# A four-layer diffusion trunk on eight cores: filter prologue woven into one stream, softmax divisors on ScalarE, attention work re-ordered, Hyena sums on VectorE

**Trace summary.** How to read it: one execution, slowest core, us unless ns; L and a number is a source line. 1 busy time by engine, 2 the same in 40 slices (tenths; PEclk the granted TensorE clock), 3 DMA queues, 4 the chain that set the end, 5 groups by cost and what they waited for, 6 DMA issues and landing times.

```text
span 4160.2 us, 51332 instructions; the slowest of 8 cores (4082.8 to 4160.2 us)
## 1 busy us (share of the span) xinstructions
PE 3341.5 (80%) x18244; PEld 1555.3 (37%) x18244; DVE 2162.1 (52%) x3422; ACT 1251.8 (30%) x1884; POOL 311.1 (7%) x407
## 2 busy tenths in 40 slices
PE   1578856877899966877899767778998888888996
PEld 1123323444344422323444322223444454554442
DVE  0354145445555634255555685545556455557558
ACT  2232122456211331334211435652113212104111
POOL 1000000000000000000000000000000131330000
PEclk8556877889789987988999988888999898999998
DMA  9312653110755362541855222007552211225211
GB/s 185 89 50 90 124 96 45 27 21 1 106 85 84 51 122 38 89 76 31 133 92 91 46 51 41 21 1 119 85 89 62 43 41 26 47 64 102 41 31 61
DMA packets 247388, 280.68 MB, mean 67 GB/s; under 512 B 14946, under 2 KB 223875, under 8 KB 247140
## 3 DMA queue, kind: packets, MB, share of 16 engines
q0 software_dynamic: 184880, 200.19, 31.4%
q1 hardware_dynamic: 62260, 77.22, 6.2%
HBM read 442.36 MB, written 26.28 MB: 113 GB/s over the span
## 4 chain that ended last, share of the span: by engine, by line
PE 62%; DVE 15%; DMA 11%; issue 7%; ACT 5%; DVEq 0%; SPq 0%; POOL 0%; ACTq 0%; POOLq 0%
PE psall L574 18%; PE psall L748 16%; DVE rec L2425 4%; PE psall L1874 3%; PE psall L1236 3%; PE psall L930 3%; PE psall L1967 3%; PE psall L1259 2%; DMA ring<-ada_w 2%; PE psall L2026 2%; PE psall L1861 2%; DMA Hscr<-hst 2%; PE psall L2008 2%; DMA ring<-mlp_w 2%; PE psall L945 2%
## 5 line engine op out<-in xcount | busy, mean ns | idle before, releaser
L748 PE MATMUL psall<-hT,ring 128*128 128x512 bf16 x3072 | 695.4, 390 | 43.5 <-DMA ring<-mlp_w 22.0
L574 PE MATMUL psall<-ring,uT 128*128 128x512 bf16 x3072 | 681.6, 385 | 9.7 <-DVE x L867 9.7
L2195 ACT ACTIVATE PT<-psall 128x1024 bf16<-128x1024 f32 (+4 forms) x480 | 461.3, 1009 | 439.8 <-PE psall L1967 204.8
L789 ACT ACTIVATE r<-psall 128x512 f32<-128x512 f32 x384 | 228.7, 598 | 967.1 <-PE psall L748 956.5
L657 DVE TENSOR_TENSOR psall<-psall,gate_bc 128x512 f32<-128x512 f32 x480 | 322.2, 695 | 324.0 <-PE psall L574 323.5
L748 PEld LDWEIGHTS psall<-hT,ring 128*128 128x128 bf16 x3072 | 305.5, 100 | 423.7 <-issue 106.7
L574 PEld LDWEIGHTS psall<-ring,uT 128*128 128x128 bf16 x3072 | 302.7, 99 | 381.8 <-issue 49.7
L835 DVE TENSOR_TENSOR uT<-r 128x512 bf16<-128x512 f32 x320 | 221.4, 692 | 396.1 <-ACT r L789 396.1
L1874 PE MATMUL psall<-ring,hT 128*128 128x512 bf16 x1056 | 281.3, 422 | 40.0 <-ACT qTc L2107 15.5
L867 DVE TENSOR_TENSOR x<-psall,x 128x512 f32<-128x512 f32 x384 | 237.4, 680 | 0.0
L2425 DVE RECIPROCAL rec<-psall 128x512 f32<-128x512 f32 x48 | 161.2, 3358 | 114.3 <-PE psall L2029 105.2
(11 more groups left out here) (207 smaller groups left out, 3914.9 us busy)
## 6 DMA issues: line engine op xcount, KB each, us to landing
ring<-mlp_w POOLq DMA_DIRECT2D x64, 1024.0 KB, 11.8
ring<-ada_w POOLq DMA_DIRECT2D x48, 1024.0 KB, 18.1
ring<-da_w_qkv POOLq DMA_DIRECT2D x14, 1024.0 KB, 13.9
ring<-na_w_qkv POOLq DMA_DIRECT2D x14, 1024.0 KB, 13.1
tab<-na_tab POOLq DMA_DIRECT2D x16, 768.0 KB, 6.3
Ht<-Hscr SPq DMA_DIRECT2D x96, 128.0 KB
Hscr<-hst SPq DMA_DIRECT2D x80, 128.0 KB
gate_bc<-gate_rows SPq DMA_DIRECT2D x16, 512.0 KB
```

Source lines behind the costliest of these rows:

```text
L574: m = pe.matmul(k.ps[:, b, :], lhsT=lhs(kc), rhs=slot[:, kc, :], start=(kc == 0), stop=(kc == 7))
L748: m = pe.matmul(k.ps[:, b, :], lhsT=slot[:, kc, mb * 128:(mb + 1) * 128], rhs=k.hT[:, kc, tb * 512:(tb + 1) * 512], start=(kc == 0), stop= ...
L789: act.activation(k.r32[:, r % 4, :], k.ps[:, b, :], AF.Relu).then_inc(*k.act_did.up("r", i, r))
L2195: act.activation(a.PT[:, n % 4, :, 0:width], k.ps[:, p:p + 2, 0:width], AF.Exp, scale=0.125).then_inc(*k.act_did.up("P", i, run, n))
```

**Old kernel.**

| what | value |
|---|---|
| time, median of 3 runs (lowest to highest) | 4156.66 us (4132.03 to 4318.73) |
| profiled execution, its own time and its span | 4161.22 us, 4160.2 us |
| busy: TensorE, VectorE, ScalarE, GpSimd | 3341.5, 2162.1, 1251.8, 311.1 us |
| TensorE busy in 0-100, 100-200, 200-300, 300-400, 400-500 us | 20, 53, 71, 84, 92 us |
| granted clock in the same five stretches | 0.86, 0.56, 0.54, 0.77, 0.86 |
| granted clock while an MLP runs undisturbed (1300-1400 us) | 1.00 |
| ScalarE exponentials of the scores, 480 | 461.3 us, 1009 ns each |
| ScalarE pass over 128x512 fp32 out of PSUM (MLP) | 598 ns |
| VectorE reciprocal 128x512, 48 | 161.2 us, 3358 ns each |
| TensorE waits for the differential combination, for Otok | 39.0 us, 25.3 us |
| state stores on the chain that ended last | pieces between 511 and 553 us, 1489 and 1538 us |

**Reference program.**

```python
def hyena_filters_fft(L, w1, b1, w2, b2, freq, w3, log_decay):
    t = jnp.arange(L, dtype=jnp.float32) / L
    ang = 2.0 * math.pi * t[:, None] * jnp.arange(1, HY_BANDS + 1, dtype=jnp.float32)
    emb = jnp.concatenate([t[:, None], jnp.cos(ang), jnp.sin(ang)], axis=-1)
    hid = jnp.sin(freq * (emb @ w1 + b1))
    hid = jnp.sin(freq * (hid @ w2 + b2))
    window = jnp.exp(-jnp.exp(log_decay.astype(jnp.float32)) * t[:, None])
    filt = ((hid @ w3).astype(jnp.float32) * window).reshape(L, HY_ORDER, 2, D_MODEL)
    ...

def mha_block(qb, k, v, scale):
    p = softmax_f32(jnp.einsum("bqhd,bkhd->bhqk", qb, k) * scale).astype(v.dtype)
    return jnp.einsum("bhqk,bkhd->bqhd", p, v)

def hyena(h, w_in, ...):
    parts = jnp.split(centred_short_conv(h @ w_in, short_w, short_b), HY_ORDER + 1, axis=-1)
    z = parts[0]
    for o in range(HY_ORDER):
        z = parts[o + 1] * (long_conv(z, freq_resp[:, o]) + z * filter_bias[o])
    return z @ w_o

def reference(...):
    for i in range(DEPTH):
        mod = jnp.split(silu(c) @ ada_w[i] + ada_b[i], 6, axis=-1)
        ...
```

**Patch.** The prologue becomes one stream: the filters come first, length 1024 before 256, with taps of the next block between the transforms of this one, the twelve modulation pieces and the token transposes at fixed places in between, the four 1024 matrices loaded once, and four staging buffers. In na and gq the divisor is exp(-ln(sum)) on ScalarE, and VectorE only multiplies. In all three attention stages half of the context projections, and the projections of the latent core, are placed by steps of the core (in front of the next value matmul); scores are issued further ahead in the latent core and one step ahead in the context core; output turns of da come later and those of its context core are evicted by ScalarE; states have four buffers. In Hyena VectorE does the sums and the token transposes of a block stand in the end of the block before it. The MLP is unchanged. The diff, cut to its core:

```diff
+def start_plan():
+    def taps(n):
+        return [("tap", n, tch, j) for tch in range(BLOCKS[n][0] // 128) for j in range(2)]
+    def specs(n):
+        return [("spec", n, fch, mi) for fch in range(BLOCKS[n][0] // 128) for mi in range(2)]
+    extra = {3 + 4 * j: [("ada", j)] for j in range(12)}
+    for blk, (x0, at) in enumerate(((8, 24), (26, 36), (38, 50))):
+        extra.setdefault(x0, []).extend(("xn", 4 * blk + t) for t in range(4))
+        extra.setdefault(at, []).append(("tr", blk))
+    plan, g = taps(0), 0
+    for n in range(4):
+        ahead = taps(n + 1) if n < 3 else taps(4) + taps(5) + taps(6) + taps(7)
+        plan += ahead[:2]
+        for m, item in enumerate(specs(n)):
+            plan += [item] + ahead[m + 2:m + 3] + extra.get(g, [])
+            g += 1
+    for n in range(4, 8):
+        plan += specs(n)
+    return plan
...
 def pe_start(k):
-    pe = k.pe
-    pe.wait_ge(*loaded(k, "ident"))
-    for j in range(12):
-        pe_ada(k, 0, j, MIX_SLOTS)
-        if j in (5, 8, 11):
+    pe, f = k.pe, k.f
+    mats = [k.weights.take((slot,), (f"{m}1024", None, 0, fb0), 512, 8) for m, fb0, slot in (("Cm", 0, 0), ("Sm", 0, 1), ("Cm", 512, 2), ("Sm", 512, 7))]
+    pe.wait_ge(*loaded(k, "hw1"))
+    for j in range(2):
+        for Ln, c0, n in chain_pieces():
+            b = k.banks.take(ALL7, "fh", j, c0)
+            pe.wait_ge(*free_bank(k, "fh", j, c0))
+            if j == 0:
+                pe.wait_ge(*loaded(k, "embT", Ln))
+                m = pe.matmul(k.ps[0:64, b, 0:n], lhsT=f.w1s[0:33, :], rhs=f.embT[0:33, c0:c0 + n], start=True, stop=True)
+            else:
+                pe.wait_ge(*loaded(k, "hw2"))
+                pe.wait_ge(*k.act_did.at("sin", 0, c0))
+                m = pe.matmul(k.ps[0:64, b, 0:n], lhsT=f.w2s[0:64, :], rhs=f.h1T[0:64, c0:c0 + n], start=True, stop=True)
+            m.then_inc(*k.pe_did.up("fh", j, c0))
+    for item in start_plan():
+        if item[0] == "tap":
+            pe_tap(k, *item[1:])
+        elif item[0] == "spec":
+            pe_spec(k, *item[1:], mats)
+        elif item[0] == "ada":
+            pe_ada(k, 0, item[1], ADA_SLOTS)
+        elif item[0] == "tr":
+            pe.wait_ge(*loaded(k, "ident"))
             for cp in range(4):
-                pe_tr(k, 0, j // 3 - 1, cp, ALL7)
-    pe_filters(k)
+                pe_tr(k, 0, item[1], cp, ALL7)
     k.pe_did.also("phase", 0)
...
+def pe_spec(k, n, fch, mi, mats):
+    pe, f = k.pe, k.f
+    Ln = BLOCKS[n][0]
+    nt = Ln // 128
+    b = k.banks.take(ALL7, "spec", n, fch, mi)
+    pe.wait_ge(*free_bank(k, "spec", n, fch, mi))
+    pe.wait_ge(*k.vec_did.at("dd", n, nt - 1))
+    if Ln == 1024:
+        w = mats[2 * (fch // 4) + mi]
+        pe.wait_ge(*landed(k, w))
+        mat, col = slot_view(k, w), fch % 4 * 128
+    else:
+        pe.wait_ge(*loaded(k, "C2S2", mi))
+        mat, col = (f.C2, f.S2)[mi], fch * 128
+    for tch in range(nt):
+        half, at = tap_place(n, tch)
+        m = pe.matmul(k.ps[:, b, :], lhsT=mat[:, tch, col:col + 128], rhs=(f.ee, f.dd)[mi][:, half, at, :],
+                      start=(tch == 0), stop=(tch == nt - 1))
+    m.then_inc(*k.pe_did.up("spec", n, fch, mi))
+    if n == 3 and fch in (3, 7):
+        k.pe_did.also("w", mats[2 * (fch // 4) + mi])
+    if fch == nt - 1 and mi == 1:
+        k.pe_did.also("specs", n)
...
+def act_window(k, taps, n, tch, j):
     act, f = k.act, k.f
+    ld = f.ldec[:, n % 2, j, :]
+    if (tch, j) == (0, 0):
+        for jj in range(2):
+            act.wait_ge(*loaded(k, "ldec", n, jj))
+            act.activation(f.ldec[:, n % 2, jj, :], f.ldec[:, n % 2, jj, :], AF.Exp).then_inc(*k.act_did.up())
+        act.wait_ge(*k.act_did.now())
+    at = taps.index((n, tch, j))
+    if at >= 2:
+        act.wait_ge(*k.vec_did.at("FB", *taps[at - 2]))
+    col = (0 if BLOCKS[n][0] == 1024 else 8) + tch
+    act.activation(f.win[:, j, :], ld, AF.Exp, scale=f.tcol[:, col:col + 1]).then_inc(*k.act_did.up("win", n, tch, j))
+    if j == 1 and tch == BLOCKS[n][0] // 128 - 1:
+        k.act_did.also("wins", n)
...
+def vec_tap(k, n, tch, j):
+    vec, f = k.vec, k.f
+    b = k.banks.of("tap", n, tch, j)
+    vec.wait_ge(*k.pe_did.at("tap", n, tch, j))
+    vec.wait_ge(*k.act_did.at("win", n, tch, j))
+    vec.wait_ge(*k.vec_did.now())
+    vec.tensor_tensor(f.FB[:, j, :], k.ps[:, b, :], f.win[:, j, :], ALU.mult).then_inc(*k.vec_did.up("FB", n, tch, j))
+    k.banks.leave(k.vec_did, "tap", n, tch, j)
+    if j == 0:
+        return
+    vec.wait_ge(*k.vec_did.now())
+    if tch == 0:
+        vec.memset(f.FB[0:1, 1, :], 0.0).then_inc(*k.vec_did.up())
+        vec.wait_ge(*k.vec_did.now())
+        if n == 1:
+            vec.wait_ge(*k.pe_did.at("fh", 1, 1024))
+            vec.wait_ge(*k.act_did.at("sin", 1, 1024))
+        if n >= 2:
+            vec.wait_ge(*k.pe_did.at("specs", min(n, 4) - 2))
+    half, at = tap_place(n, tch)
+    vec.tensor_tensor(f.ee[:, half, at, :], f.FB[:, 0, :], f.FB[:, 1, :], ALU.add).then_inc(*k.vec_did.up())
+    vec.tensor_tensor(f.dd[:, half, at, :], f.FB[:, 1, :], f.FB[:, 0, :], ALU.subtract).then_inc(*k.vec_did.up("dd", n, tch))
...
-def pool_sums(k, blocks):
-    pool, h = k.pool, k.h
-    for o, cb in blocks:
-        for u in range(12):
-            n = k.y_seq
-            k.y_seq += 1
-            P = h.t32[:, n % 2]
-            Y = h.Y[:, u % 3]
-            pool.wait_ge(*k.vec_did.at("P", o, cb, u))
-            if u >= 3:
-                pool.wait_ge(*k.pe_did.at("I", o, cb, u - 3))
-            elif n >= 3:
-                po, pc = k.y_blocks[(o, cb)]
-                pool.wait_ge(*k.pe_did.at("I", po, pc, 9 + u))
-            pool.tensor_tensor(Y[:, 0, :], P[:, 0, 0:256], P[:, 1, 256:512], ALU.add).then_inc(*k.pool_did.up())
-            pool.tensor_tensor(Y[:, 1, :], P[:, 0, 256:512], P[:, 1, 0:256], ALU.subtract).then_inc(*k.pool_did.up("Y", o, cb, u))
-            k.pool_did.also("sum", n)
+def vec_sums(k, o, cb, u, n):
+    vec, h = k.vec, k.h
+    P = h.t32[:, n % 2]
+    Y = h.Y[:, u % 3]
+    if u >= 3:
+        vec.wait_ge(*k.pe_did.at("I", o, cb, u - 3))
+    elif n >= 3:
+        po, pc = k.y_blocks[(o, cb)]
+        vec.wait_ge(*k.pe_did.at("I", po, pc, 9 + u))
+    vec.wait_ge(*k.vec_did.at("P", o, cb, u))
+    vec.tensor_tensor(Y[:, 0, :], P[:, 0, 0:256], P[:, 1, 256:512], ALU.add).then_inc(*k.vec_did.up())
+    vec.tensor_tensor(Y[:, 1, :], P[:, 0, 256:512], P[:, 1, 0:256], ALU.subtract).then_inc(*k.vec_did.up("Y", o, cb, u))
...
+    order = [(0, 0), (0, 1), (1, 0), (1, 1), (0, 2), (0, 3), (1, 2), (1, 3)]
+    after = dict(zip(order, order[1:]))
     def block(o, cb):
-        out = [("zt", o, cb, g) for g in range(3)]
+        out = [("zt", o, cb, g) for g in range(3)] if (o, cb) == (0, 0) else []
         out += [("F", o, cb, 0), ("F", o, cb, 1)]
         for u in range(12):
             if u + 2 < 12:
...
             out.append(("I", o, cb, u))
             if u == 8:
                 out.append(("E", o, cb, "c"))
+            if u >= 10 and (o, cb) in after:
+                out += [("zt",) + after[o, cb] + (g,) for g in ((0, 1) if u == 10 else (2,))]
         out.append(("E", o, cb, "l"))
...
 def core_plan(kind, run, fill):
     pieces = core_pieces(kind, run)
-    plan = [("S", run, 0), ("S", run, 1)]
-    late = {}
+    plan, late, issued = [], {}, 0
+    early = kind == "da" and run == "l"
+    def parts(s):
+        out, heavy = ([], [], []), 0
+        for item in fill.get(s, []):
+            heavy += item[0] in HEAVY
+            out[min(max(heavy, 1), 3) - 1].append(item)
+        return out if early else (out[0] + out[1], [], out[2])
+    plan += parts(0)[0]
     for n, (s, at, of, segs) in enumerate(pieces):
-        if n + 2 < len(pieces):
-            plan.append(("S", run, n + 2))
+        if at == 0:
+            here = (parts(s)[0] if s > 0 and not early else []) + parts(s)[1]
+            between = spread(parts(s)[2], 0, of - (2 if early else 1)) if parts(s)[2] else {}
+        ahead = n + (1 if run == "c" else 3 if at == 0 else 2)
+        while issued < len(pieces) and issued <= ahead:
+            plan.append(("S", run, issued))
+            issued += 1
+            if at == 0 and issued == min(n + (2 if run == "c" else 3), len(pieces)):
+                plan += here
+                here = []
+        if at == 0:
+            plan += here
+        if early and at == of - 1:
+            plan += parts(s + 1)[0]
         plan.append(("AV", run, n))
         if at == of - 1:
             plan.append(("fin", run, s))
             if kind == "da":
-                gap = 1 if run == "c" else 3
-                late.setdefault(n + gap, []).append(("unit", run, s))
-                late.setdefault(n + gap + 1, []).append(("oT", run, s))
+                late.setdefault(n + (1 if run == "c" else 4), []).append(("unit", run, s))
+                late.setdefault(n + (3 if run == "c" else 7), []).append(("oT", run, s))
         plan += late.pop(n, [])
```

(147 more changed lines are left out.)

396 lines of the change are left out of this document (170 added, 226 removed).

**Outcome.** Change in run time: -11.3%.

The changed kernel takes 0.8873 of the time of the kernel before, 95% interval 0.8798 to 0.8948, that is about 3672 us. (The median of its four executions, 3855.55 us, also counts two in which the cores of one die ran at a lower clock; the ratio rests on the other two, of 3671.08 and 3675.18 us.) The profiled execution (3675.18 us, span 3673.8) is 486 us shorter than the profiled one of before, which at 4161.22 us was one of the longer ones; of these 486 us some 20 are that scatter, and 466 (4138 to 3672) are the change.

A forecast was written before the change was run, and what follows sets the result against it. The prediction took TensorE to bound the kernel almost everywhere. Prologue 125, divisors 120, rest of attention 70 and Hyena 5 made 320 us off 4157, so 3837; it predicted 3840 us, between 3740 and 3940.

The forecast's parts named there:

- Prologue: said to end at 370 us: Prologue: some 300 us of TensorE work plus 70 us of additions ends at 370 us instead of 495, saving 125 us.
- a tap was priced at 1.73 us: Prologue: sixteen fp32 taps hold TensorE for 27.7 us, so the new order's 80 taps need 139 us.
- 70 us were added: Prologue: 30 us for first loads and the sine chain, 40 us for tails and stretches at the lower clock.
- Divisors: said 120 us off na and gq: na and gq: shorter divisors and projections before the next value matmul remove 120 of 164 us of TensorE waits.
- The length of the divisor: na and gq: two ScalarE passes replace a 3.37 us reciprocal; 48 divisors lose some 2.1 us each, 100 us.
- its 70 us: Attention beyond divisors: four state buffers, half the context projections moved into the core and later output turns save 70 us.
- case for a slower kernel: Whole kernel: exponentials delay divisors, VectorE's Hyena work starves TensorE, stores pace the prologue; about 4260 us, slower 0.02.
- Hyena: said 5 us off: Hyena: sums on VectorE at 0.35 us each add 67 us there; shorter hand-over and earlier transposes save 5 us.

**Why the prediction had the direction and missed the size.**

**The outcome.** The change took about 466 us off (4138 to 3672 us, ratio 0.8873). Its main causes are two: in na and gq the shorter divisor together with the new order of the work (208 us by the medians over the cores, 202 on the slowest), and the prologue's new order (191 and 202 us). Runs show the parts of the first; of the second they show 93 and 54 us, and the rest is read from waits. The prediction said 320 us and 3840 us, with 3740 as its lower end. The sources were named rightly; the sum was short in these two terms. In part that is because it priced waits and not what TensorE's clock gives back. The same 18244 matmuls keep TensorE busy 3341.5 us before and 3181.8 after on the slowest cores, and 140 us less in the medians: that stood in no term as such. A small error adds to these: the sum starts from 4157 us, and the kernel before takes 4138.

**Prologue: said to end at 370 us with 125 saved; it ended at 276, with 202 saved** (from the first attention projection, which stood at 478 us before; the prediction counted from 495, where a load of the next stage starts, and from 478 its 370 us are 108 saved. In the medians over the cores the prologue went from 468.7 to 277.8 us, 191 saved). Two steps failed. First, a tap was priced at 1.73 us, from a block of 16 taps in 27.64 us. That block ran at a granted clock of 0.50, the lower level; the transforms beside it in the same sum were taken at the upper one. Between bf16 transforms a tap takes 1.05 us; the first 18 still took 1.73, and the 80 taps 100 us instead of 139. The whole prologue keeps TensorE busy 253 us, not the 300 of the sum. Second, 70 us were added for the first loads, the sine chain and tails, and TensorE is idle for only 276 - 253 = 23.

Two runs split the gain. With the twelve modulation pieces back in front of the taps, TensorE waited 90.7 us for their weights and the prologue took 369 us instead of 276. With all transforms of a filter block first and then all taps of the next, instead of one between the other, it took 330 us and the whole kernel 3715 us instead of 3672. These are 93 and 54 us, and as each was measured alone, the two need not add exactly. What is left of the 202, some 55 us, was not isolated. Before the change TensorE also waited 46.0 us for the taps' weights and 15.2 us for the embedding, and both are gone except for 4.4 us, which would fit; that is argued from the traces.

**The clock in those runs.** In the prologue with blocks the trace shows 1.00 while 13 taps follow dense transforms, and 0.62 in the 14 us after, in which TensorE ran out of VectorE's results. What let the clock fall is not shown: in an earlier block of the same run TensorE was busy for 11.76 of 12 us with seven taps, and the clock was 0.54 there, and no run separates the short waits before it from the taps themselves. The price is small in that run, 7 us of busy time. Before the change the taps started behind waits, at the lower level, and stayed at 0.50 through 54 us of taps alone; the transforms lifted it to 0.95. The Trainium skill, in "TensorE: Matmul & The Clock Gate", section "What's actually happening", describes a clock with two states, 1.2 GHz by default and 2.4 GHz once the array is busy. The rows show these two levels. In one thing the trace differs: TensorE was busy with fp32 taps for 54 of 58 us and the clock stayed at the lower level, and here the measurement decides.

**Divisors: said 120 us off na and gq; the two stages lost 202 us on the slowest cores, 208 in the medians.** The length of the divisor was sized rightly. Put alone into the old order, ScalarE's two passes (624 and 629 ns, against 3358 for the reciprocal) took 110 us off the kernel, and the estimate of 48 times 2.1 us is 100. What was under-sized is the order of work, to which the sum gave 20 us of its 120. With VectorE's reciprocal kept and everything else changed, na fell from 503.2 to 387.6 us and gq from 478.6 to 439.5 in the medians, together 155 us. In na this holds the four state buffers too, which the prediction counted in its 70 us and no run separates: ScalarE's waits for state stores there, 34.8 us before, are gone, and 16.2 us of TensorE's waiting with them. Order and divisor overlap: taking the divisors back out of the changed kernel cost only 54 us. The clock is part of it again: on the slowest cores the same matmuls of na are busy 382 us before and 338 after, as the granted clock goes from 0.85 to 0.95, so each microsecond of wait removed gave back more than itself. The order did that: with the reciprocal kept the clock in na is 0.95 too, and with the divisor alone it is 0.88.

**The delay behind exponentials.** The prediction's case for a slower kernel had ScalarE delay each divisor behind its exponentials. With the divisor alone in the old order, it was the other way round: value matmuls waited 61 us for exponentials that stood behind the divisor. With scores issued further ahead they wait 12.4 us in the latent cores and 5.2 in the context cores, and the score matmuls of the latent cores, da's included, wait 24.0 us instead of 9.3.

**da, states and turns: said 70 us; measured 35 in da, and nothing in the MLP behind it.** Of the waits named, Otok fell from 25.3 to 10.6 us, while the wait for the differential combination stayed, 39.0 to 35.7, and the key and query transposes traded one wait for another: 34.6 us behind VectorE's evictions of the context output turns went, and the wait for VectorE's rotary results grew from 4.3 to 33.9 us. The stage is 552 us with TensorE at 0.86. The state buffers also act in na, where their part is not separated from the new order of the work.

**Hyena: said 5 us off; measured 20, none of it from the sums.** With the sums back on GpSimd the kernel took 3671.37 us, ratio 0.8865 against 0.8873: no difference. A sum on VectorE takes 425 and 419 ns for 256 columns, not the 350 taken as half of a 512-column product, so VectorE carries 81 us more, not 67. It had the room: 138 us of idle before the products in the kernel before. The gain is left to the token transposes that now stand in the end of the block before, the only part of the change that the Hyena core kept in that run, 24 us in the medians. TensorE's waits at these transposes and at the forward transforms for the gated blocks and their turned tokens fell from 53.4 to 35.9 us, the same with the sums on either engine.

**To carry to other kernels.**

Before a duration from a trace goes into a sum, read the granted clock of its stretch; a matmul priced at the lower level is nearly twice what it costs in a dense stream (1.73 us for a tap against 0.88 right behind dense transforms). Take stage lengths from several cores before a difference between two of them is explained: one MLP that nobody had changed showed 22 us on the slowest cores and nothing in the medians. Put large loads that nothing needs at once behind the first compute, not ahead of it: here that order alone was worth 93 us. When two cures act on one wait, here a shorter divisor and work placed in front of the next matmul, their gains do not add (105 and 155 us of the two stages alone, 208 together), and a faster pass on a shared engine needs the work behind it issued further ahead.

**What the runs showed that was not expected.**

In the first 55 us the clock rows read 1.00, but matmuls take the time of the lower level: the first eight of the transforms, at 55.06 us, take 3.57 us, and the next eight 1.90, and the first 18 taps take 1.73 us each. The Trainium skill, in "TensorE: Matmul & The Clock Gate", section "Wait — 56ns, not 53.3ns?", gives 426.7 ns from start to start for 512 columns at the lower level and 215.7 ns at the upper. By that, 3.57 us for eight is the lower level (3.57 / 8 = 446 ns) and 1.90 us the upper one (1.90 / 8 = 238 ns, each with the end of its last matmul), though the row says 1.00 for both. So at the start of this span the durations decide, not the clock row.

Taking GpSimd's sums away did not make VectorE's products faster: they take 685 ns with GpSimd's 139 us of sums in the same stage and 686 without. The Trainium skill, in "SBUF — State Buffer", section "Who interferes with whom", says that a VectorE instruction with at most one SBUF input, outside the two-port modes, does not contend with GpSimd. The product reads PSUM and one SBUF operand, and the trace agrees.
